# Neighbourhood attention in an encoder block on eight cores: one unit for eight query rows, a head and a column chunk

**Trace summary.** The page is one execution under the profiler, slowest core; times in us unless marked ns, Lnnn a source line. Parts: engine busy times, 40 slices in busy tenths (PEclk is TensorE's granted clock), DMA queues, the critical chain, the costliest instruction groups (busy, mean ns, idle before and its releaser), DMA issues.

```text
span 2008.0 us, 36636 instructions; the slowest of 8 cores (1985.6 to 2008.0 us)
## 1 busy us (share of the span) xinstructions
PE 1706.8 (85%) x11084; PEld 1026.0 (51%) x11084; DVE 1115.8 (56%) x2508; ACT 995.7 (50%) x2098; POOL 735.2 (37%) x722
## 2 busy tenths in 40 slices
PE   2419998876789999999947998888687999999998
PEld 1204542223467777777724554222245777777774
DVE  0003436653567777777723444666255777777774
ACT  0026656754555445444425664666364544554452
POOL 3233305315543333333453331520655333333333
PEclk9658995558899999999978999555798999999999
DMA  9972109529891101101462100950999310011011
GB/s 129 150 174 98 35 1 138 97 72 192 225 152 43 34 32 43 43 22 44 86 178 99 67 31 25 139 107 32 133 276 148 74 43 33 33 44 43 22 43 43
DMA packets 139320, 171.90 MB, mean 86 GB/s; under 512 B 98918, under 2 KB 99046, under 8 KB 137848
## 3 DMA queue, kind: packets, MB, share of 16 engines
q0 software_dynamic: 110432, 60.04, 24.8%
q1 hardware_dynamic: 28696, 109.52, 15.8%
HBM read 195.99 MB, written 33.57 MB: 114 GB/s over the span
## 4 chain that ended last, share of the span: by engine, by line
PE 64%; ACT 7%; POOL 7%; DVE 6%; issue 6%; DMA 6%; POOLq 3%; DVEq 1%; ACTq 0%; SPq 0%
PE ps L830 28%; PE ps L845 14%; PE ps L708 6%; PE ps L695 6%; POOLq L605 3%; PE ps L779 3%; PE ps L762 3%; DMA s_arena<-w_ada 3%; DMA x<-s_arena 3%; DVE s_arena L1229 2%; DVE ps L1146 2%; ACT s_arena L957 1%; PE ps L659 1%; POOL s_arena L1252 1%; ACT s_arena L971 1%
## 5 line engine op out<-in xcount | busy, mean ns | idle before, releaser
L830 PE MATMUL ps<-s_arena 128*128 128x258 bf16 x5632 | 682.9, 275 | 22.6 <-DVE s_arena L1212 16.2
L830 PEld LDWEIGHTS ps<-s_arena 128*128 128x128 bf16 x5632 | 550.6, 98 | 170.5 <-issue 25.8
L1326 POOL TENSOR_TENSOR s_arena<-s_arena 128x256 bf16<-128x256 f32 x352 | 256.8, 732 | 583.0 <-ACT s_arena L1015 550.8
L1209 DVE SCALAR_TENSOR_TENSOR s_arena<-ps,s_convw,s_arena 128x256 f32<-128x256 f32 x704 | 336.7, 478 | 195.4 <-ACT s_arena L1003 167.5
L1003 ACT ACTIVATE s_arena<-ps,s_convb,s_convw 128x256 f32<-128x256 f32 x352 | 198.7, 564 | 466.9 <-PE ps L830 466.8
L1212 DVE SCALAR_TENSOR_TENSOR s_arena<-ps,s_convw,s_arena 128x256 f32<-128x256 f32 x704 | 340.2, 483 | 75.2 <-DVE s_arena L1209 2.3
L845 PE MATMUL ps<-s_arena 128*128 128x512 bf16 x1408 | 366.8, 382 | 12.6 <-DVE s_arena L1229 7.6
L1007 ACT ACTIVATE s_arena<-ps,s_convb,s_convw 128x256 f32<-128x256 f32 x352 | 195.9, 557 | 16.9 <-POOL s_arena L1326 16.9
L845 PEld LDWEIGHTS ps<-s_arena 128*128 128x128 bf16 x1408 | 135.1, 98 | 126.9 <-issue 35.5
L779 PE MATMUL ps<-s_arena 128*128 128x192 bf16 (+5 forms) x576 | 137.7, 336 | 51.8 <-ACT s_arena L957 39.9
L957 ACT ACTIVATE s_arena<-ps 128x360 bf16<-128x360 f32 (+7 forms) x288 | 129.0, 466 | 90.0 <-DVE ps L1146 84.7
(11 more groups left out here) (81 smaller groups left out, 1451.0 us busy)
## 6 DMA issues: line engine op xcount, KB each, us to landing
s_arena<-w_up POOLq DMA_DIRECT2D x88, 256.0 KB, 15.6
s_arena<-xs SPq DMA_DIRECT2D x37, 512.0 KB, 5.2
s_arena<-xp SPq DMA_DIRECT2D x32, 512.0 KB, 5.9
x<-s_arena SPq DMA_DIRECT2D x32, 512.0 KB, 7.9
s_arena<-x SPq DMA_DIRECT2D x32, 512.0 KB, 3.3
s_arena<-w_ada POOLq DMA_DIRECT2D x48, 256.0 KB, 12.6
s_arena<-w_down POOLq DMA_DIRECT2D x44, 256.0 KB, 32.5
s_arena<-rpbT SPq DMA_DIRECT2D x8, 1160.0 KB, 6.8
```

Of the source, the lines that this page charges most:

```text
L830: ins = pe.matmul(bank(2 * st_ + which)[:, 0:258], lhsT=wup_u[j][:, kc, which * 128:(which + 1) * 128], rhs=h2T[:, kc, grp * 256:grp * 256 ...
L1209: dve.scalar_tensor_tensor(out=buf, in0=bank(2 * st_ + w)[:, 0:256], scalar=cw[:, ch, 0:1], in1=buf, op0=ALU.mult, op1=ALU.add).then_inc(d ...
L1326: pool.tensor_tensor(out=G[:, k % GSLOTS, :], in0=cv[st_], in1=sg[st_], op=ALU.mult).then_inc(g_G, 1)
```

**Timings so far.**

| what | value |
|---|---|
| time, median of 3 runs | 2004.43 us (2001.93 to 2004.65) |
| time of the profiled execution | 2009.61 us |
| its span, slowest core | 2008.0 us |
| PE, PEld busy | 1706.8, 1026.0 us |
| DVE, ACT, POOL busy | 1115.8, 995.7, 735.2 us |
| attention, first score matmul to last output matmul, part 0 | 303.5 to 436.9 us |
| the same, part 1 | 1249.9 to 1407.9 us |
| mean granted clock of TensorE, all cores | 0.863 to 0.868 |

**Reference program.**

```python
def neighborhood_attention(q, k, v, rpb):
    B, T, H, hd = q.shape
    rows = T // GRID_W
    kh = min(WIN_ROWS, rows)
    kw = WIN_COLS
    qg = q.reshape(B, rows, GRID_W, H, hd)
    kg = k.reshape(B, rows, GRID_W, H, hd)
    vg = v.reshape(B, rows, GRID_W, H, hd)
    cols = jnp.arange(GRID_W)
    col_start = jnp.clip(cols - kw // 2, 0, GRID_W - kw)
    col_idx = col_start[:, None] + jnp.arange(kw)[None, :]
    dc = col_idx - cols[:, None] + (WIN_COLS - 1)
    scale = HEAD_DIM ** -0.5

    def row_block(r):
        rs = jnp.clip(r - kh // 2, 0, rows - kh)
        q_r = lax.dynamic_index_in_dim(qg, r, axis=1, keepdims=False)
        k_rows = lax.dynamic_slice_in_dim(kg, rs, kh, axis=1)
        v_rows = lax.dynamic_slice_in_dim(vg, rs, kh, axis=1)
        k_nb = k_rows[:, :, col_idx]
        v_nb = v_rows[:, :, col_idx]
        s = jnp.einsum('bqhd,biqjhd->bhqij', q_r, k_nb)
        dr = rs + jnp.arange(kh) - r + (WIN_ROWS - 1)
        bias = rpb[:, dr[None, :, None], dc[:, None, :]]
        s = s.astype(jnp.float32) * scale + bias.astype(jnp.float32)[None]
        p = jax.nn.softmax(s.reshape(B, H, GRID_W, kh * kw), axis=-1)
        p = p.reshape(B, H, GRID_W, kh, kw).astype(v.dtype)
        return jnp.einsum('bhqij,biqjhd->bqhd', p, v_nb)

    out = lax.map(row_block, jnp.arange(rows))
    return jnp.transpose(out, (1, 0, 2, 3, 4)).reshape(B, T, H * hd)
...
def encoder_layer(...):
...
    h = rmsnorm(x, norm1_g) * (1 + sc1) + sh1
    proj = jnp.einsum('btd,de->bte', h, w_in)
    q, k, v, u = jnp.split(proj, [ATT_WIDTH, 2 * ATT_WIDTH, 3 * ATT_WIDTH], axis=-1)
    q = rmsnorm(q.reshape(B, T, N_HEADS, HEAD_DIM), q_norm_g)
    k = rmsnorm(k.reshape(B, T, N_HEADS, HEAD_DIM), k_norm_g)
    v = v.reshape(B, T, N_HEADS, HEAD_DIM)
    a = neighborhood_attention(q, k, v, rpb)
    p = multiscale_pool(u, w_pool, pool_scale)
    mixed = jnp.einsum('bte,ed->btd', jnp.concatenate([a, p], axis=-1), w_out)
    x = x + g1 * mixed

    h = rmsnorm(x, norm2_g) * (1 + sc2) + sh2
    up = dwconv3(jnp.einsum('btd,df->btf', h, w_up), conv_w, conv_b)
    gate, val = jnp.split(up, 2, axis=-1)
    y = jnp.einsum('btf,fd->btd', jax.nn.silu(gate) * val, w_down)
    return x + g2 * y
```

**Modification.** Attention now goes by block of 8 query rows, head and chunk, in both parts. The keys that a block can see lie in two key tiles, which start 4 rows above and 4 rows below its first row. Their two score matmuls write one bank side by side; one bias add, one exp and two matmuls with v follow. The far tile leaves out the first query row, except in block 0. The order is block by block, and in it head by head: 128 units for each part (128 and 160 before). Five banks hold scores and three hold outputs, in turn; the lag of the product with v is four units. The reciprocal of the denominators (Ln, then Exp with scale -1) takes its Exp for two heads at once. The bias table is loaded and masked for each block and head, 32 times for each part, 16 rows of 80 columns each (8 times with 22 or 29 rows before), with four buffers. The prompt part now has the key tiles of the sample part: five groups of tiles in the projection for four, with five rows of zero keys above and four below, and eight more items of u and v. The loads of eight w_up blocks are issued at every second table, from the third on.

```diff
-KR0 = [0, -5]
-QR0 = [0, -1]
+KR0 = -5
+QR0 = -1
 NQC = 34 * 64
 CHUNK_Q = [(0, 24), (8, 40), (24, 56), (40, 64)]
 CHUNK_TAB = [0, 24, 24, 56]
 TABW = 80
-SREAD = 4
-PVLAG = 3
-NORMLAG = 5
+NSB = 5
+NOB = 3
+PVLAG = 4
+NORMLAG = 6
 PTN = 8
+NTAB = 4
+NBH = 32
+NUNIT = 4 * NBH
...
+def table_rows(b):
+    near = [(4 + j, (b == 0 and j < 4) or (b == 3 and j > 4)) for j in range(8)]
+    far = [(j - 4, (b == 0 and j < 4) or (b == 3 and j > 4)) for j in range(0 if b == 0 else 1, 8)]
+    return near, far
+
+
+def far_first(b):
+    return 0 if b == 0 else 1
+
+
+TABR = 16
+VARIANT = [0, 1, 1, 2]
+VBLOCK = [0, 1, 3]
...
-GROUPS = [[[0, 1, 2, 3], [4, 5, 6, 7], [8, 9, 10, 11], [12, 13, 14, 15]],
+GROUPS = [[[0, 1], [2, 3, 4, 5], [6, 7, 8, 9], [10, 11, 12, 13], [14, 15]],
...
-            q, k = (0, 512, row * 64), (0, 512, row)
+            q, k = (0, 128 * len(tiles), (row + 1) * 64), (0, 128 * len(tiles), row + 5)
...
+        nr = min(8, 2 * len(tiles))
+        p0 = 64 if part == 0 and gi == 0 else 0
+        items += [(gi, 'u', 4 * gi + ch, ch, r0, nr, p0) for ch in range(4)]
+        items += [(gi, 'v', 4 * gi + ch, ch, r0, nr, p0) for ch in range(4)]
...
-        tab = [af32(o, [max(TABR), TABW]) for o in (170, 64, 73.5)]
+        tab = [af32(o, [TABR, TABW]) for o in (170, 175, 64, 69)]
...
-                for u in range(8 * NTP + PVLAG):
-                    if u < 8 * NTP:
-                        h, T, ch = u // NTP, u % NTP // 4, u % 4
-                        kt = KT[part][T]
+                for u in range(NUNIT + PVLAG):
+                    if u < NUNIT:
+                        b, h, ch = u // 32, u // 4 % 8, u % 4
                         hs = slice(64 * (h % 2), 64 * (h % 2) + 64)
                         q0, q1 = CHUNK_Q[ch]
-                        r0 = kt['kr0'] - KR0[part]
-                        n = (kt['hi'] - kt['lo']) * (q1 - q0)
-                        qv = qT[hs, h // 2, (kt['lo'] - QR0[part]) * 64:(kt['hi'] - QR0[part]) * 64]
-                        if u >= 4:
-                            pe.wait_ge(a_P, s0 + u - 3)
-                        pe.matmul(bank(4 + u % 4)[:, 0:n], lhsT=kT[hs, h // 2, ch, 16 * r0:16 * r0 + 128],
-                                  rhs=qv.rearrange("p (r x) -> p r x", x=64)[:, :, q0:q1], start=True,
-                                  stop=True).then_inc(p_S, 1)
+                        w = q1 - q0
+                        if u >= NSB:
+                            pe.wait_ge(a_P, s0 + u - NSB + 1)
+                        Sb = bank(NOB + u % NSB)
+                        qv = qT[hs, h // 2, 64 * (8 * b + 1):64 * (8 * b + 9)].rearrange("p (r x) -> p r x", x=64)
+                        j0 = far_first(b)
+                        pe.matmul(Sb[:, 0:8 * w], lhsT=kT[hs, h // 2, ch, 16 * (8 * b + 1):16 * (8 * b + 9)],
+                                  rhs=qv[:, :, q0:q1], start=True, stop=True)
+                        pe.matmul(Sb[:, 8 * w:(16 - j0) * w], lhsT=kT[hs, h // 2, ch, 16 * (8 * b + 9):16 * (8 * b + 17)],
+                                  rhs=qv[:, j0:8, q0:q1], start=True, stop=True).then_inc(p_S, 1)
                     v = u - PVLAG
                     if v >= 0:
-                        h, T, ch = v // NTP, v % NTP // 4, v % 4
+                        b, h, ch = v // 32, v // 4 % 8, v % 4
                         q0, q1 = CHUNK_Q[ch]
-                        lo = KT[part][T]['lo']
+                        w = q1 - q0
+                        j0 = far_first(b)
+                        bh = v // 4
+                        if ch == 0 and bh >= NOB:
+                            pe.wait_ge(d_cat, c0_ + bh - NOB + 1)
+                        elif ch == 0 and part == 1:
+                            pe.wait_ge(d_hcat, 2)
                         pe.wait_ge(a_P, s0 + v + 1)
-                        for ra, rb in pv_pieces(part, T):
-                            b = ra // 8
-                            first = T == first_of_block(part, b) and ch == 0
-                            if first and h > 0:
-                                pe.wait_ge(d_cat, c0_ + 4 * (h - 1) + b + 1)
-                            elif first and part == 1:
-                                pe.wait_ge(d_hcat, 2)
-                            O = bank(b).rearrange("p (r x) -> p r x", x=64)
-                            ins = pe.matmul(O[:, ra - 8 * b:rb - 8 * b, q0:q1],
-                                            lhsT=vaug[:, 4 * T + ch, h // 2, 64 * (h % 2):64 * (h % 2) + 128],
-                                            rhs=PT[v % PTN][:, (ra - lo) * (q1 - q0):(rb - lo) * (q1 - q0)],
-                                            start=first, stop=False, skip_group_check=True)
-                        ins.then_inc(p_PV, 1)
+                        O = bank(bh % NOB).rearrange("p (r x) -> p r x", x=64)
+                        vs = slice(64 * (h % 2), 64 * (h % 2) + 128)
+                        P = PT[v % PTN]
+                        pe.matmul(O[:, :, q0:q1], lhsT=vaug[:, 4 * b + ch, h // 2, vs], rhs=P[:, 0:8 * w],
+                                  start=(ch == 0), stop=False, skip_group_check=True)
+                        pe.matmul(O[:, j0:8, q0:q1], lhsT=vaug[:, 4 * b + 4 + ch, h // 2, vs],
+                                  rhs=P[:, 8 * w:(16 - j0) * w], start=False, stop=(ch == 3),
+                                  skip_group_check=True).then_inc(p_PV, 1)
...
-                for u in range(8 * NTP + NORMLAG):
-                    if u < 8 * NTP:
-                        h, T, ch = u // NTP, u % NTP // 4, u % 4
-                        kt = KT[part][T]
-                        q0, q1 = CHUNK_Q[ch]
-                        n = (kt['hi'] - kt['lo']) * (q1 - q0)
+                for u in range(NUNIT + NORMLAG):
+                    if u < NUNIT:
+                        n = (16 - far_first(u // 32)) * (CHUNK_Q[u % 4][1] - CHUNK_Q[u % 4][0])
                         act.wait_ge(d_bias, s0 + u + 1)
                         if u >= PTN:
                             act.wait_ge(p_PV, s0 + u - PTN + 1)
-                        act.activation(out=PT[u % PTN][:, 0:n], in_=bank(4 + u % 4)[:, 0:n],
+                        act.activation(out=PT[u % PTN][:, 0:n], in_=bank(NOB + u % NSB)[:, 0:n],
                                        func=AF.Exp).then_inc(a_P, 1)
                     v = u - NORMLAG
-                    if v >= 0:
-                        h = v // NTP
-                        vh = slice(64 * (h % 2), 64 * (h % 2) + 64)
-                        dh = slice(64 - 64 * (h % 2), 128 - 64 * (h % 2))
-                        for blk in CLOSING[part].get(v % NTP, []):
-                            k = c0_ + 4 * h + blk
-                            act.wait_ge(p_PV, s0 + v + 1)
-                            if 4 * h + blk >= 2:
-                                act.wait_ge(d_cat, k - 1)
-                            act.activation(out=rd[k % 2][vh, :], in_=bank(blk)[dh, :], func=AF.Ln).then_inc(a_lnden, 1)
-                            act.wait_ge(a_lnden, k + 1)
-                            act.activation(out=rd[k % 2][vh, :], in_=rd[k % 2][vh, :], func=AF.Exp,
-                                           scale=-1.0).then_inc(a_rden, 1)
+                    if v >= 0 and v % 4 == 3:
+                        bh = v // 4
+                        h = bh % 8
+                        pr = c0_ // 2 + bh // 2
+                        rdp = rd[pr % 2]
+                        act.wait_ge(p_PV, s0 + v + 1)
+                        if bh >= 4:
+                            act.wait_ge(d_cat, c0_ + bh // 2 * 2 - 2)
+                        act.activation(out=rdp[64 * (h % 2):64 * (h % 2) + 64, :],
+                                       in_=bank(bh % NOB)[64 - 64 * (h % 2):128 - 64 * (h % 2), :],
+                                       func=AF.Ln).then_inc(a_lnden, 1)
+                        if h % 2 == 1:
+                            act.wait_ge(a_lnden, c0_ + bh + 1)
+                            act.activation(out=rdp, in_=rdp, func=AF.Exp, scale=-1.0).then_inc(a_rden, 1)
...
-                for u in range(8 * NTP + NORMLAG + 1):
-                    if u < 8 * NTP:
-                        h, T, ch = u // NTP, u % NTP // 4, u % 4
-                        kt = KT[part][T]
+                for u in range(NUNIT + NORMLAG + 1):
+                    if u < NUNIT:
+                        bh, ch = u // 4, u % 4
                         q0, q1 = CHUNK_Q[ch]
                         w = q1 - q0
-                        t0 = CHUNK_TAB[ch]
-                        if u % NTP == 0:
-                            dve.wait_ge(g_tab, 8 * part + h + 1)
+                        nr = 16 - far_first(u // 32)
+                        if ch == 0:
+                            dve.wait_ge(g_tab, c0_ + bh + 1)
                         dve.wait_ge(p_S, s0 + u + 1)
-                        for r, nr, tr in kt['segs']:
-                            a = (r - kt['lo']) * w
```

(119 more changed lines are left out.)

113 lines of the change are left out of this document (38 added, 75 removed).

**After the run.** The kernel now needs 0.61% more time.

The changed kernel takes 2017.28 us, the kernel before 2004.54 us on the same chip (medians of 4 runs each): a ratio of 1.0061, 95% interval 1.0039 to 1.0082. One of the four runs before took 2159.84 us; the ratio leaves such slow runs out, in which one half of the cores, where their clocks are on record, shows a lower granted clock. The profiled execution took 2018.11 us, the span of its slowest core (core 4) is 2016.2 us.

What follows compares the result with a forecast made beforehand. The prediction took attention to be bound by TensorE at its lower clock. Prompt attention +2, sample attention -23 and the prompt's projection +16 us summed to -5 us, a little less by density: 1997 us, range 1956 to 2022.

Steps and rivals of the forecast that it cites:

- a sum of -5 us: Whole kernel: +2 us prompt attention, -23 us sample attention and +16 us prompt projection, a little less by density.
- 21 us back from attention: Attention of both parts: +2 us in the prompt part and -23 us in the sample part.
- The projection, forecast at +16 us: Prompt's input projection: its 145 us grow by about 16 us, from u and v items and pooling, less a few.
- eight more u and v items: Prompt's projection: eight items of eight matmuls each, 64 at 0.24 us, add 15 us.
- four more pooling steps: Prompt's projection: four added pooling steps cost some 4 us.
- Sample attention, forecast at 135 us (-23): Sample part's attention: 135 us after the change, 23 us less, with most waits for VectorE and ScalarE hidden.
- The forecast of 125 to 138 us: TensorE's busy time in each part's attention: 91 us of streaming plus 512 matmuls at 66 to 92 ns extra.
- a surcharge of 66 to 92 ns for each matmul: Attention: TensorE time per matmul beyond streaming, 66 ns from the prompt part before and 92 ns from the sample part.
- deeper buffering hides the waits: Attention: five score banks and a lag of four units should hide most waits for VectorE and ScalarE; 135 us a part.
- Prompt attention, forecast at +2 us: Prompt part's attention: 135 us after the change, 2 us more, now streaming 109,312 columns in 512 matmuls.
- the forecast's way to end slower: Attention: loads of 655 KB tables pace it at 4.6 us a head and block, 147 us a part, about 2020 us.
- the way to end much faster: Attention: denser matmuls let the clock rise, some 115 us a part and 1955 us; held less likely than not.

**Why the prediction was wrong.**

The prediction was 1997 us, 7 us faster, by a sum of -5 us; the kernel became 13 us slower, 2017.3 us, within the range of 1956 to 2022 us but on the other side. The main cause: the prompt's projection, with its start, became 25.9 us longer (147.4 to 181.2 us for the stage, a start 7.9 us earlier), while attention, over both parts, gave back only 13.4 us. Taking the new zeroing away from GpSimd and halving the sums of the u and v items of the two smaller groups brought that projection from 181.2 down to 163.8 us, and the kernel back to 0.9988 of the time before. The forecast had 16 us for the projection and 21 us back from attention: it was 10 us off in the one and 8 us in the other, both the same way.

- **The projection, forecast at +16 us.** The terms that were in the sum are about what came: eight more u and v items (15 us; the busy time of their line rose by 15.9 us) and four more pooling steps (4 us; the busy time of the pooling matmuls rose from 21.9 to 26.9 us). Leaving 64 of the u and v matmuls out gave 9.5 us of the stage, and not 15, as TensorE stood still for 3.7 us more without them. The step that failed is one that the sum put at nothing: the zeroing of padded rows, 9.3 us of GpSimd instructions that stood in order ahead of two things: the writing of ones into v, for which ScalarE's first copy waits, and the next normalised tiles, which TensorE transposes. ScalarE stood 14.8 us and TensorE 7.5 us. Moved to VectorE, which had nothing to do at that time, the same zeroing cost the stage 9.9 us less, and with its later start counted in 7 us less. The diff showed these lines.
- **Sample attention, forecast at 135 us (-23).** Measured as the forecast was, from the first score matmul to the last output matmul, it went from 158.2 to 139.9 us (-18.3). The lower work of TensorE was right: its busy time fell from 129.2 to 119.9 us for the same 109,312 columns. The forecast of 125 to 138 us for it went by a surcharge of 66 to 92 ns for each matmul, and that was the wrong unit. 109,312 columns at 1.2 a ns are 91 us; what was left was 238 ns for each of 160 units (a unit is the score and output matmuls of one step of the loop) in the sample's attention before and 225 ns for each of 128 after, although the matmuls went from 416 to 512. In the prompt's attention before, with 94,976 columns, it was 249 ns for each of 128. What failed is the step that deeper buffering hides the waits: 29.0 us of waits for exp became 19.8 us of waits for a free output bank.
- **Prompt attention, forecast at +2 us.** By the same measure it went from 133.7 to 139.7 us, 6 us more. TensorE's busy time rose from 111.0 to 119.9 us, less than forecast, but the waits that were to be hidden stayed: 21.4 us for the output bank, against 22.8 us before for banks and exp together.
- **What these waits are.** VectorE runs in order, and the product that frees a bank stood right behind the start of the reciprocal on ScalarE. With the pairing of heads alone undone, the waits for the bank vanished and attention still took 144.3 us, since VectorE then stood 48.3 us for the reciprocals with bias adds behind them. With the product two units later as well, attention took 125.4 and 125.2 us (143.0 and 143.2 in the changed kernel, from stage to stage) and the kernel 0.989 of the time before. So the 18 us that attention could have given in each part went into one hand-over between two engines, and not into the size of the units. The kernel before had this hand-over too: VectorE stood 32.1 and 43.3 us in it for reciprocals. What a later product would have given there was not tried. The Trainium skill's page "TensorE: Matmul & The Clock Gate" says under "Architectural detail: the array is 16× 32×32, not 1× 128×128" that the queues of ScalarE and VectorE are strict FIFO, and only TensorE's may pull weight loads ahead; the trace agrees for VectorE, where in the hand-over at 395.75 us a bias add whose scores were written by 395.9 us started only at 398.31 us, behind the two products.
- **The tables, the forecast's way to end slower.** The kernel did end slower, but not by this way. GpSimd was busy for 96 of 142 us with tables and loads, and with 28 of 32 tables of each part left out attention gained 1 us (143.0 to 142.0, 143.2 to 142.2). The forecast's 4.6 us a head and block for this case came from no trace; attention did take 4.5 us a head and block, for another reason, and that this case ends near 2020 us, where the kernel did, is luck.
- **The clock, the way to end much faster.** It stayed at 0.50, the 1.2 GHz level, in every attention stage of every profiled execution, on all cores, even where TensorE was busy for 97% of 120 us. The prediction was right to leave a rise out of the sum. The same page of the Trainium skill, under "What's actually happening", says that "the default state is throttled, and activity releases the throttle". The projection agrees (granted clock 0.95 to 0.98 over the stage); attention does not, where a busy TensorE alone did not release it. The attention stage differs in that half of its matmuls (the scores) contract over 64 rows and not 128; that this is why was not tested.

What stays open: of the 25.9 us some 7 us are left with the zeroing on VectorE and 64 matmuls left out (the scores then start at 306.3 us, and 299.5 us before). TensorE is then busy for 151.3 us of that projection on core 4, 10.9 us more than before; 5.0 us of this answer to the pooling matmuls, and the rest was not told apart. That the u and v items add their cost is shown only by leaving out half of their sums, not by a kernel that computes the right u and v without them.

**What to carry to other kernels.**

Before counting on a queue of five buffers, look for the instruction in it that waits for another engine in order: a product taken two units later, and not right behind the request for its input, was worth 18 us in each of two stages of 143 us (with the pairing of heads undone, which alone gave nothing), more than the whole change of the units. Cost every new instruction of a diff on the engine and at the place where it stands, zeroing too: 9.3 us of memsets on an engine that is 42% busy over the span held two others, since they stood ahead of what those waited for. And if an edit that takes a wait away changes no time, read the waits again before blaming the next suspect.

**What the runs showed of the hardware.**

A TensorE busy for 97% of 120 us stayed at a granted clock of 0.50 throughout. In attention, TensorE's time over its columns is spent where scores (64 rows of the array) and outputs (128 rows) take turns, and not at each matmul. One unit after the change and the start of the next:

```profile
391.71 0.34 PE L738 MATMUL ps<-s_arena 64*128 64x192 bf16 x1
391.85 0.34 PE L740 MATMUL ps<-s_arena 64*128 64x168 bf16 x1
392.12 0.34 PE L757 MATMUL ps<-s_arena 128*128 128x192 bf16 x1
392.26 0.35 PE L759 MATMUL ps<-s_arena 128*128 128x168 bf16 x1
392.54 0.34 PE L738 MATMUL ps<-s_arena 64*128 64x192 bf16 x1
```

Within a kind the next matmul starts 0.14 us after one of 192 columns; from one kind to the other it starts 0.27 to 0.28 us after one of only 168 columns, which at 1.2 a ns are 0.14 us. Two such turns are the 225 ns a unit, but for some overlap within a kind. Whether it is the rows or something else that differs between the two kinds was not tested.

The projection's u and v matmuls with 64 stationary columns are no cheaper than those with 128: in the groups of only two tiles, once the clock had risen, eight with 512 streamed columns took 1.91 us, and eight of the full ones 1.89 us.

A memset of 64 partitions by 3072 bf16 elements took GpSimd 2.65 us and VectorE 2.62 us: here VectorE was no faster at it.
